# A two-block sequence model on one core: the mLSTM z branch kept by token, its gate rows in half the products, and the first layer's rows turned channel block by channel block behind ten dummy products

**Profiler page.** How to read it: one execution, slowest core, us unless ns; L and a number is a source line. 1 busy time by engine, 2 the same in 40 slices (tenths; PEclk the granted TensorE clock), 3 DMA queues, 4 the chain that set the end, 5 groups by cost and what they waited for, 6 DMA issues and landing times.

```text
span 923.5 us, 14570 instructions
## 1 busy us (share of the span) xinstructions
PE 869.5 (94%) x5694; PEld 704.0 (76%) x5694; DVE 573.2 (62%) x1115; ACT 254.4 (28%) x550; POOL 96.0 (10%) x102
## 2 busy tenths in 40 slices
PE   9999999999999997768899999999999999999996
PEld 8888887888656544333789987988878998888885
DVE  5388857646222222103587798878757779987794
ACT  3356333013111210012245053133121704313311
POOL 5265000021000000001000000060000000006011
PEclk9999999999999998889899999999999999999999
DMA  9959985899999999999453543223544433522321
GB/s 332 411 212 337 377 326 197 329 423 420 380 423 420 421 421 419 421 422 409 96 192 132 215 150 138 92 92 110 191 156 168 169 147 139 213 102 92 114 92 47
DMA packets 35417, 229.58 MB, mean 249 GB/s; under 512 B 6017, under 2 KB 6049, under 8 KB 8721
## 3 DMA queue, kind: packets, MB, share of 16 engines
q1 hardware_dynamic: 31232, 222.05, 61.5%
q0 software_dynamic: 1312, 4.71, 1.4%
q10 hardware_dynamic: 2800, 1.85, 0.6%
HBM read 227.54 MB, written 1.06 MB: 248 GB/s over the span
## 4 chain that ended last, share of the span: by engine, by line
PE 76%; DVE 10%; SPq 6%; DMA 4%; issue 2%; ACT 1%; DVEq 0%; ACTq 0%
PE bank L503 12%; PE bank L973 12%; PE bank L1105 10%; PE bank L940 6%; SPq L1229 6%; PE bank L816 5%; PE bank L969 4%; PE bank L1002 3%; PE bank L715 3%; DMA s<-in_w_gate 3%; PE bank L830 3%; PE bank L786 2%; PE bank L877 2%; PE bank L545 2%; PE bank L1017 1%
## 5 line engine op out<-in xcount | busy, mean ns | idle before, releaser
L503 PE MATMUL bank<-hT,ring 128*128 128x256 f32 x512 | 113.6, 380 | 0.0
L503 PEld LDWEIGHTS bank<-hT,ring 128*128 128x128 f32 x512 | 96.1, 190 | 13.7 <-issue 0.8
L1960 DVE TENSOR_TENSOR x<-bank,x 128x512 f32<-128x512 f32 x32 | 22.1, 692 | 108.4 <-issue 78.6
L1105 PE MATMUL bank<-ring,s 128*128 128x256 f32 x256 | 58.3, 380 | 1.0 <-issue 1.0
L940 PE MATMUL bank<-hT,ring 128*128 128x256 f32 x256 | 55.6, 379 | 0.0
L1105 PEld LDWEIGHTS bank<-ring,s 128*128 128x128 f32 x256 | 48.3, 190 | 8.1 <-issue 1.7
L940 PEld LDWEIGHTS bank<-hT,ring 128*128 128x128 f32 x256 | 48.5, 190 | 6.5
L816 PE MATMUL bank<-s,z 128*32 128x256 f32 (+1 forms) x416 | 40.5, 420 | 10.0 <-DMA s<-in_w_gate 6.3
L2462 POOL TENSOR_TENSOR z<-ring 128x1024 f32<-128x1024 f32 x4 | 9.4, 2352 | 376.6 <-PE bank L973 376.5
L816 PEld LDWEIGHTS bank<-s,z 128*32 128x32 f32 (+1 forms) x416 | 22.7, 125 | 29.3 <-issue 20.4
L816 PE MATMUL bank<-ring,z 128*32 128x256 f32 (+1 forms) x336 | 37.7, 399 | 6.1 <-DMA ring<-in_w_gate 3.5
(11 more groups left out here) (501 smaller groups left out, 1839.4 us busy)
## 6 DMA issues: line engine op xcount, KB each, us to landing
ring<-in_layer_pieces SPq DMA_DIRECT2D x64, 1024.0 KB, 5.0
ring<-in_first_pieces SPq DMA_DIRECT2D x48, 1024.0 KB, 7.8
s<-in_w_up SPq DMA_DIRECT2D x14, 1024.0 KB, 23.5
s<-in_w_down SPq DMA_DIRECT2D x14, 1024.0 KB, 26.0
s<-in_w_gate SPq DMA_DIRECT2D x12, 1024.0 KB, 23.6
ring<-in_w_gate SPq DMA_DIRECT2D x11, 1024.0 KB, 21.4
ring<-in_w_up SPq DMA_DIRECT2D x10, 1024.0 KB, 21.7
ring<-in_w_down SPq DMA_DIRECT2D x8, 1024.0 KB, 25.5
```

What stands on the lines that cost most here:

```text
L503: mm = pe.matmul(b[:, 0:T], w[:, (k0 + kb) * CW + m * P:(k0 + kb) * CW + (m + 1) * P], rhs[:, kb, :], start=(kb == 0), stop=(kb == nk - 1))
L1105: mm = pe.matmul(product_at(p, i), ys[r][:, kb, :], ws[w][:, kb, :], start=(kh == 0 and kb == 0), stop=(kh == 1 and kb == 3))
```

**Old kernel.**

| what | us |
|---|---|
| median of 3 runs (lowest, highest) | 925.58 (925.42, 927.05) |
| the profiled execution's own time | 925.27 |
| span in its trace, first to last instruction | 923.5 |
| PE busy, as the profile counts it | 869.5 |
| DVE busy | 573.2 |
| ACT busy | 254.4 |
| POOL busy | 96.0 |

**Computes.**

```python
for l in range(2):
    h = rms_norm(x, norm_g[l]) * (1 + scale) + shift
    u = h @ w_in[l]
    rg_x, rg_z, ml_x, ml_o, ml_z = split(u)                  # 1024 columns each
    y_rg = rglru(conv(rg_x)) * silu(rg_z)
    y_ml = mlstm_branch(ml_x, ml_o, ...) * silu(ml_z)
    x = x + gate * (concat([y_rg, y_ml]) @ w_out[l])

def mlstm_branch(xm, o_pre, ...):
    xc = silu(conv(xm))
    q, k, v = block_diag(xc, w_q), block_diag(xc, w_k), block_diag(xm, w_v)
    gates = concat([q, k, v]) @ w_if + b_if                  # 3072 x 8: 4 input, 4 forget gates
    cell = mlstm_chunkwise(q, k * 256 ** -0.5, v, gates[:, :4], log_sigmoid(gates[:, 4:]))
    h = sigmoid(o_pre) * cell                                # 4 heads of 256
    h = h * rsqrt(mean(h * h) + EPS)                         # within a head
    return h * head_g
```

**Change tried.** It has four parts, all in the second block.

1. **z by token.** `zm` becomes token-major, and `mz0`, `mz1` go the way of `mo`: 28 products of 256 columns a pair in place of 56 of 128.
2. **z and the head's weight.** DVE multiplies norm and z into `hh` in one step for each head and chunk, 8 steps in place of DVE's 4 and ACT's 4; PE's turn of `hh` waits for two of them at a time. ACT, not DVE, takes the turned blocks out of the banks, with the head's weight as its scale.
3. **Gate rows.** The weight columns are padded from 8 to 32 for each channel block; one product of 32 columns gives all 8 gates of a block, 24 products in place of 48. ACT copies the bank (four partial sums at 32 rows' distance) to `gate_parts`, and two products with a 0/1 matrix `selg` add the partial sums, between the third and the fourth product of `mo1`. DVE adds the bias straight from the bank. The padded weights no longer have a place of their own: POOL loads them for each layer into a part of `ws`, for layer 0 behind its last work on the experts, for layer 1 behind `first_rows`.
4. **The first turn.** Ahead of the wait for the experts PE does ten products of ones into an idle bank. Layer 0 then waits for both halves of `rdiag` and turns channel block by channel block, both token halves of a block in a row. Layer 1 keeps its order.

```diff
+WARM_TURN = 10
...
+        wif = ws_t[:, 1024:1792].rearrange("p (k c) -> p k c", k=24)
+        gate_parts = ws_t[:, 1792:2048]
-        wif = sb("wif", [P, LAYERS, 24, 8])
+        selg = sb("selg", [P, 2 * MLH])
-        zr, zm = v8(z0), v8(z1)
+        zr, zm = v8(z0), z1[:, :].rearrange("p (t c) -> p t c", t=TT)
...
                     if l == 0:
+                        for _ in range(WARM_TURN):
+                            pe.matmul(psum[2][:, 0:P], allone[:, :], allone[:, :], start=True, stop=True)
                         pe.wait_ge(S["moe_out"], 4)
-                    for tt in range(TT):
-                        pe.wait_ge(S["diag_ready"], TT * l + tt + 1)
-                        for kb in range(KB):
...
+                        pe.wait_ge(S["diag_ready"], TT)
+                    for kb, tt in ([(kb, tt) for tt in range(TT) for kb in range(KB)] if l else
+                                   [(kb, tt) for kb in range(KB) for tt in range(TT)]):
+                        if l and kb == 0:
+                            pe.wait_ge(S["diag_ready"], TT * l + tt + 1)
...
-                        if key in ("mo", "mo1"):
+                        if key in BY_TOKEN:
                             for kb in range(4):
                                 mm = pe.matmul(half, h_block(r, kb), ws[w][:, kb, :], start=(kb == 0), stop=(kb == 3))
...
-                        for k in range(lo, hi, 2):
-                            for odd in range(2):
-                                src = (mqT, mkT, mvT)[k // 8]
-                                for g in range(2):
-                                    q = 32 * (2 * odd + g)
-                                    mm = pe.matmul(gates[q:q + MLH, 0:T], wif[:, l, k + odd, g * MLH:(g + 1) * MLH],
-                                                   src[:, k % 8 + odd, :], start=(k == 0), stop=(k == 22))
+                        for k in range(lo, hi):
+                            src = (mqT, mkT, mvT)[k // 8]
+                            q = 32 * (k % 4)
+                            mm = pe.matmul(gates[q:q + 32, 0:T], wif[:, k, :], src[:, k % 8, :],
+                                           start=(k < 4), stop=(k >= 20))
                         return mm
+                    def gate_sums():
+                        pe.wait_ge(S["gates_copied"], l + 1)
+                        for g in range(2):
+                            mm = pe.matmul(gates[32 * g:32 * g + MLH, T:2 * T], selg[:, g * MLH:(g + 1) * MLH], gate_parts,
+                                           start=True, stop=True)
+                        mm.then_inc(B.done, 1)
...
-                    gate_rows(16, 24).then_inc(B.done, 1)
-                    for i in range(2, 7):
+                    gate_rows(16, 24).then_inc(S["gates_done"], 1)
+                    in_product("mo1", 2)
+                    gate_sums()
+                    for i in range(3, 7):
                         in_product("mo1", i)
...
-                                pe.wait_ge(S["hq_ready"], l + 1)
-                                pe.wait_ge(S["hq_ready_a"], l + 1)
                                 pe.wait_ge(B.free, B.put)
                                 for n in range(KB // 2):
+                                    pe.wait_ge(S["hq_ready"], 8 * l + 2 * n + 2)
...
                 pair_copy("mo1")
+                act.wait_ge(S["gates_done"], l + 1)
+                step(f(gate_parts, B.bank(B.upto(f"gr{l}"))[:, 0:T], ACT.Copy), S["gates_copied"])
...
-                for h in range(MLH):
-                    hv = hh[:, 1, h * MLD:(h + 1) * MLD]
-                    ins = f(hv, hv, ACT.Copy, scale=small[:, 24 + MLH + h:25 + MLH + h])
...
+                for n in range(KB // 2):
+                    b = Y.take(act)
+                    for i in range(2):
+                        m = 2 * n + i
+                        step(f(ymT[:, m, :], b[:, i * T:(i + 1) * T], ACT.Copy, scale=colM[:, l, 8 + m:9 + m]),
+                             Y.free if i else None)
...
-                for r in range(4):
-                    step(v.tensor_copy(rows[:, r, :], b[32 * r:32 * r + MLH, 0:T]), B.free if r == 3 else None)
                 for r in range(2):
-                    step(stt(rows[:, r, :], rows[:, r, :], bif[:, l, r:r + 1], rows[:, 2 + r, :], ALU.add, ALU.add))
+                    step(tsc(rows[:, r, :], b[32 * r:32 * r + MLH, T:2 * T], bif[:, l, r:r + 1], None, ALU.add),
+                         B.free if r else None)
...
                 for h in range(MLH):
-                    hv = hh[:, 0, h * MLD:(h + 1) * MLD]
-                    ins = tsc(hv, hv, small[:, 24 + h:25 + h], None, ALU.mult)
...
+                    for c in range(TT):
+                        hv = hh[:, c, h * MLD:(h + 1) * MLD]
+                        step(stt(hv, hv, small[:, 24 + c * MLH + h:25 + c * MLH + h], zm[:, c, h * MLD:(h + 1) * MLD],
+                                 ALU.mult, ALU.mult), S["hq_ready"])
                 weight_sums(0, 1, (0, 1, 2))
-                for m in range(KB):
-                    i = m % 2
-                    if i == 0:
-                        b = Y.take(v)
-                    step(stt(ymT[:, m, :], b[:, i * T:(i + 1) * T], colM[:, l, 8 + m:9 + m], zm[:, m, :], ALU.mult, ALU.mult),
-                         Y.free if i else None)
+                v.wait_ge(Y.free, 4 * (l + 1))
                 row_sums()
...
             g.wait_ge(*chunk_free[max(E0 + m for m in range(3 * EXPERTS) if slot[E0 + m] == RING + 11)])
+            g.dma_start(wif, a["if_cols"][0].rearrange("p (k c) -> p k c", k=24)).then_inc(S["gate_b_loaded"], 16)
             g.wait_ge(S["diag_ready"], 2)
...
+                if l + 1 < LAYERS:
+                    g.wait_ge(S["gates_done"], l + 1)
+                    g.dma_start(wif, a["if_cols"][l + 1].rearrange("p (k c) -> p k c", k=24)).then_inc(S["gate_b_loaded"], 16)
```

More of the change, by code:

```diff
@@ L396, in build @@
         chunk_of = {tag: L0 + i for i, tag in enumerate(tail)}
+        BY_TOKEN = ("mo", "mo1", "mz0", "mz1")
         IN_KEYS = ("rz0", "rz1", "mx0", "mo", "mo1", "mz0", "mz1")
@@ L423, in pair_parts @@
         def pair_parts(key):
-            if key in ("mo", "mo1"):
-                c = 2 * CW if key == "mo1" else 0
-                return tuple(oth[:, tt, c + j * CW:c + (j + 1) * CW] for tt in (1, 0) for j in range(2))
+            if key in BY_TOKEN:
+                c = 2 * CW if key in ("mo1", "mz1") else 0
+                of = zm if key in ("mz0", "mz1") else oth
+                return tuple(of[:, tt, c + j * CW:c + (j + 1) * CW] for tt in (1, 0) for j in range(2))
             m = 4 * int(key[2])
@@ L431, in pair_parts @@
                              for h, n in ((1, 0), (1, 1), (0, 0), (0, 1)))
-            z = zr if key[0] == "r" else zm
-            return tuple(z[:, m + 2 * n:m + 2 * n + 2, h * P:(h + 1) * P] for h, n in ((1, 0), (1, 1), (0, 0), (0, 1)))
+            return tuple(zr[:, m + 2 * n:m + 2 * n + 2, h * P:(h + 1) * P] for h, n in ((1, 0), (1, 1), (0, 0), (0, 1)))
         def pair_half(key, bank, i):
             half = bank[:, i * CW:(i + 1) * CW]
-            return half if key in ("mo", "mo1") else half.rearrange("p (m t) -> p m t", m=2)
+            return half if key in BY_TOKEN else half.rearrange("p (m t) -> p m t", m=2)
         def product_at(p, i):
@@ L1607, in z_tanh @@
                         act.wait_ge(S["zm_ready"], 2 * l + 1)
-                    m = 4 * int(key[2])
-                    step(f(zth, zm[:, m:m + 4, :], ACT.Tanh, scale=0.5), S["zth_ready"])
+                    c = 2 * CW * int(key[2])
+                    step(f(zth, zm[:, :, c:c + 2 * CW], ACT.Tanh, scale=0.5), S["zth_ready"])
                 pair_copy("mz0")
```

41 lines of the change are left out of this document (20 added, 21 removed).

**Effect.** Run time went down by 0.62%.

Measured: **920.55 us** (919.85 to 922.28) beside 925.58 for the kernel before; the ratio is **0.9938**, 95% interval 0.9922 to 0.9955. That is faster, by 0.45 to 0.78%, with 919.2 forecast.

The account below looks back on a forecast made before the run. PE was taken to bound the kernel, three quarters of the path that ends last. Gains 0.5 + 0 + 2.5 + 3.0 + 0.4 = 6.4 off 925.27 gave 918.9, with the median's 0.31 919.2 us; range 916.0 to 922.4.

Parts of the forecast that it names:

- Layer 0: Stretch from v to layer 0's first value product: cheaper gate rows and z_mul(0) ending behind POOL's earlier subtraction gain 2.5 us.
- The bound of 1.2: Low bound of layer 0's gain ahead of the first value product, if the clock falls as in layer 1: 1.2 us.
- the sign given for wrong: At the gates: DVE starting on them more than 3.5 us behind the gate rows would show the forecast wrong.
- The 30.8 us from the gate rows' end to the first value product: In layer 0, a sign of being right: the first value product comes 30.8 us behind the end of its gate rows.
- Layer 1: Up to layer 1's first value product: 3.5 us earlier if the clock holds, 2.4 if it falls again; 3.0 taken.
- Gate rows' cost: 48 records of 58 ns, two sums 0.45 us, two DVE steps 1.0 us; PE ahead by 2.2 us.
- `mz1`: Second z pair by token: four products between PE's waits for DVE save 0.23 us a layer, 0.5 in all.
- The estimate of 0.28: Saving per z pair by token from the skill's product cost: 0.28 us, against 0.41 from the profile rows, which decide.
- `hh`: PE's turn of the head rows: 3.3 us as before with ACT's copies at 0.48, nothing gained.
- Turn: First turn: ten dummies cut idleness to 3.6 us, the clock still falls, a loss of 1.6 and the 0.3 wait; 0.4 gained.
- The first rival: Clock holds all through: 1.7 us more at the first turn, 0.5 more in layer 1, 917.0 us; chance 0.2.
- The rival of the clock behind `mz0`: Clock falls behind mz0 in both layers, where PE has small products and waits, and late in the turn: 922.4; chance 0.18.

Follow-up runs that it names:

- the second execution: The changed kernel run once more with nothing changed, also called the repeated run; ratio to the kernel before 0.9940 (0.9925 to 0.9954).

**Why the prediction came out as it did.**

The total was near, 5.2 us in the traces for 6.4, with one term off by more than half and an unforeseen 0.36 that offset a part of it. Two terms came out in size partly by luck, as said below.

**Layer 0 (2.5 forecast, 1.05 in the profile): mis-sized.** The mechanism of `z_mul(0)` was right: it ended 1.08 behind a subtraction of POOL, and a plain shift of its old 3.02 us would have been wrong. But in the profiled execution it was PE, slowed by its half clock, that reached the first value product last. The term held the clock at full speed. With 24 dummies, where it did hold in layer 0, the stretch is 39.19, a gain of 2.25 on 41.44; the missing 0.25 goes with POOL, whose third subtraction ended 37.3 behind v there (604.52, 567.24), not the 36.9 forecast. In the profiled execution a fall of the clock took 0.67 more and a late weight piece 0.53. The bound of 1.2, given for a clock that falls, was the better guess, and the sign given for wrong, DVE starting more than 3.5 us behind the gate rows, did show here: 3.6. In the second execution, without the late piece, it was 2.6. The 30.8 us from the gate rows' end to the first value product came out at 32.2.

**Layer 1 (3.0, measured 2.96): right in size by luck.** 3.0 lay between 3.5 with a held clock and 2.4 without. The clock held, but PE stood 0.56 idle for DVE, which the forecast of 3.5 had not: DVE's chain ended at 39.2 behind v, and with POOL or the z step moved away PE's own end shows at 38.47. Of the 2.96, 1.81 is part 3 (41.00, 39.19); by subtraction, an estimate, z by token's 0.42 leaves 0.73 for the clock that fell in the kernel before and not here. The Trainium skill (SBUF — State Buffer, section "SBUF: two separate sides") has VectorE and GpSimd lock each other out by the instruction. The z step agrees, with its end 1.07 to 1.09 us behind a subtraction of POOL in both layers of all eleven traces that run the two side by side, the kernel before among them, and its 1.22 with POOL held back. Where the clock holds it costs 0.7 to 1.0 us a layer (39.19 and 39.50 beside 38.47 and 38.52).

**Gate rows' cost:** 59.6 ns a record for 58, sums 0.53 for 0.45, two DVE steps of 0.48 and 0.49 for 1.0. PE came out 5.45 - 3.39 = 2.06 ahead for 2.2: right to 0.15.

**`mz1` (0.5, measured 0.48):** 0.34 and 0.14 in the profile; undoing it gives 0.24 a layer. `mz0`'s 0.41 a pair stands as well, 12.50 and 12.09. The estimate of 0.28 from the Trainium skill (TensorE: Matmul & The Clock Gate, Part 1) falls short of it.

**`hh` (0, measured 0):** 3.31 for 3.3, ACT's copies 0.48, DVE's eight steps 4.13 for 4.1.

**Turn (0.4, measured 0.38):** of that 0.17 is luck, as the experts ended earlier, and 0.21 the change's own. The idle time came to 3.66 for 3.6, the clock still fell, later, and the turn took 5.44 at 0.69. The first rival, that the dummies hold the clock, failed for ten and holds for 24. The advice of the Trainium skill (TensorE: Matmul & The Clock Gate, "Why this matters for your kernels") against long idle gaps agrees with the turns behind 5.89, 3.66 and 0.54 us of idleness. Ten dummies left a gap that was still too long here.

**Not foreseen:** 0.36 between the layers. In the kernel before DVE paused for 0.40 us there while it waited for nothing that the trace shows, ahead of its row norms; in the changed kernel it did not. The kernel before has this one trace; what it was stays open.

**The rival of the clock behind `mz0`** came true in one layer, and its reason bears out in part. In the six traces, of five kernels, that keep the changed kernel's gates and z pairs with the small products behind `mz0`, the clock fell in 7 of 12 layers; in the four with them between `mz0`'s last products, in 0 of 8. So the order matters, as far as twenty layers can show it. The rival's reason named waits of PE as well, and none stands ahead of these falls: before each of the seven PE had been busy without a pause for 19 us or more. Why one layer falls and the other not is open, as the kernel with the old gate rows, with the small products behind the pair as well, held in both.

**What to carry to other kernels.**

Count how long an engine's idle time is, not whether it got some dummies: ten bridged over a third of the wait and bought 0.5 us at best, 24 bridged nearly all of it and bought 1.6 more. Where several engines end a stretch within a us of each other, price a change by the stretch with its clock held and with it fallen, and look which engine's end shows when the last one is moved away; small products between large ones kept the clock up in 8 of 8 layers here, but paid only once DVE's step was out of the way too (the two stretches together 77.04 us, without that 79.01). A step on DVE that meets POOL's large steps is to be costed by the end of POOL's, and moved off the path if another engine waits for it.

**What was not expected of the hardware.**

The granted clock fell to half behind `mz0` while PE was busy without a pause (4.00 of 4.00 us at 0.57 in the repeated run), behind 2.2 us of products with four columns or four rows. DVE's step of 1.22 us took 1.58 to 3.02 beside POOL, always to 1.07 to 1.09 us behind the end of one of its subtractions, and the subtraction that followed it, where one did, took 3.22 in place of 2.36, so both engines lost. DVE could begin on the same weight piece 5.00 and 6.35 us behind the end of v in two executions of one kernel.
